# Output job 3 of the first layer: from direct to split weights, its first half begun before the last head

## The diff under test

Job 3 moves from the direct to the split form (`FIRST_O` 4 to 3). Its first eight products (heads 0 and 1) are issued inside the direct jobs' order, after their third head and before their last; its other eight follow the direct jobs. Two chunks change their kind in `OUT_ORDER`, and job 3's direct chunks are gone from the loads' direct part. The three weight slots that opened at the last two output chunks and the first MLP chunk now open at the output chunks `OUT_LAST - 3` to `OUT_LAST - 1`. `split_by`, which says up to which chunk the splits go ahead of each residual, counts from the new `OUT_FIRST`.

```diff
--- before.py
+++ after.py
@@ -73,7 +73,7 @@
 MASK_SLOTS = 3
 MASK_MORE = 4
 PROBS = 3
-FIRST_O, OPEN_O, FIRST = 4, 3, 4
+FIRST_O, OPEN_O, FIRST = 3, 3, 4
 GATE_RAW = 2
 RAW_FIRST, RAW_OUT, RAW_LATE = 8, 3, 3
 TOK = WIN // 2
@@ -100,7 +100,7 @@
 
 
 EARLY = 6
-OUT_ORDER = "DDDSDSSS" "DDD" "DSS" "SSUUU" "FFF" "F" "UUU"
+OUT_ORDER = "DDDSSSSS" "DDD" "SSS" "SSUUU" "FFF" "F" "UUU"
 
 
 def chunk_plan():
@@ -289,7 +289,7 @@
 V_FIRST, V_LAST, UP_FIRST = NTH["w_v", 0], NTH["w_v", RET_HEADS * DV_T - 1], NTH["up0", FIRST]
 OUT_FIRST, OUT_LAST = NTH["w_o", 2 * FIRST_O], NTH["w_o", 2 * KT - 1]
 W_SINCE = {n: slot for slot, n in enumerate(
-    [V_FIRST - KT + 2, V_FIRST - KT + 3, V_FIRST + 2, OUT_LAST - 1, OUT_LAST, UP_FIRST], W_SLOTS)}
+    [V_FIRST - KT + 2, V_FIRST - KT + 3, V_FIRST + 2, OUT_LAST - 3, OUT_LAST - 2, OUT_LAST - 1], W_SLOTS)}
 assert len(W_SINCE) == W_MORE
 W_SPIN, W_TURNS, W_MASKS = list(W_SINCE)[3:]
 
@@ -564,7 +564,7 @@
 
         def split_by(m):
 
-            return (OUT_FIRST + 4, OUT_FIRST + 4, OUT_FIRST + 4, OUT_FIRST + 4, OUT_LAST - 1, UP_FIRST, UP_FIRST + 1, UP_FIRST + 3)[m]
+            return (OUT_FIRST + 4, OUT_FIRST + 4, OUT_FIRST + 4, OUT_FIRST + 6, OUT_FIRST + 8, UP_FIRST, UP_FIRST + 1, UP_FIRST + 3)[m]
 
         def free(job):
             return bank_free[PLACE[job][0]]
@@ -779,13 +779,14 @@
                         release(mm)
                     owed[0] += last[nth[i]] == i
 
-            def t_form(jobs, chunks, right, ready=None, told=False):
-
-
-
-
-                banks, slots = [bank(job) for job in jobs], {}
-                order = [(j, k) for k in range(chunks * KT) for j in range(len(jobs))]
+            def t_form(jobs, chunks, right, ready=None, told=False, half=None):
+
+
+
+
+                banks, slots = [PLACE[job][0] if half == 1 else bank(job) for job in jobs], {}
+                tiles = range(chunks * KT) if half is None else range(half * KT, (half + 1) * KT)
+                order = [(j, k) for k in tiles for j in range(len(jobs))]
                 nth = [k // KT * len(jobs) + j for j, k in order]
                 last = {n: i for i, n in enumerate(nth)}
                 done = (set() if told else {0}) | {last[n - 1] + 1 for n in range(1, len(last))}
@@ -1014,11 +1015,17 @@
             o_order += [(j, k) for j in range(OPEN_O) for k in range(KT, own_heads)]
             o_order += [(j, k) for k in range(own_heads, 2 * KT) for j in range(OPEN_O)]
             o_order += [(j, k) for j in range(OPEN_O, FIRST_O) for k in range(KT, 2 * KT)]
+            def split_heads(m, ready=False, half=None):
+
+                t_form([("o", m)], 2, lambda k: y_split[k // (2 * DV_T)][:, k % (2 * DV_T), :, :],
+                       ready=(lambda k: pe.wait_ge(y_lo, k // DV_T + 1)) if ready else None, half=half)
+
             d_form([("o", m) for m in range(FIRST_O)], 2, lambda k: y[:, k, :], ready=y_ready, order=o_order,
-                   between={2 * KT: lambda: head_mean(RET_HEADS - 1)})
-            for m in range(FIRST_O, KT):
-                t_form([("o", m)], 2, lambda k: y_split[k // (2 * DV_T)][:, k % (2 * DV_T), :, :],
-                       ready=(lambda k: pe.wait_ge(y_lo, k // DV_T + 1)) if m == FIRST_O else None)
+                   between={2 * KT: lambda: head_mean(RET_HEADS - 1),
+                            FIRST_O * own_heads: lambda: split_heads(FIRST_O, ready=True, half=0)})
+            split_heads(FIRST_O, ready=True, half=1)
+            for m in range(FIRST_O + 1, KT):
+                split_heads(m)
 
             part = [None]
```

## The computation

```python
def retention_mixer(x, w_in, gn_g, w_out):
    ...
    o = (o_intra + o_cross.transpose(1, 0, 2, 3, 4)).reshape(B, S, RET_HEADS, RET_DV)
    y = jax.nn.silu(g) * head_layer_norm(o, gn_g)
    return y.astype(x.dtype) @ w_out

def reference(...):
    ...
        x = layer_norm(alpha * x + h, ln_mix_g[i], ln_mix_b[i])
        x = layer_norm(alpha * x + sq_relu_mlp(x, mlp_w1[i], mlp_w2[i]), ln_ffn_g[i], ln_ffn_b[i])
```

## Where the time went without the edit

| | before |
|---|---|
| median of 3 runs | 654.16 us (653.74 to 654.21) |
| profiled execution, its own time | 654.16 us |
| its span on the slowest core | 652.4 us (cores 650.8 to 652.4) |
| TensorE (PE) matmul busy | 646.7 us, 99% |
| VectorE (DVE) busy | 467.8 us, 72% |
| ScalarE (ACT) busy | 340.8 us, 52% |
| DMA | 143.19 MB, mean 219 GB/s |
| granted TensorE clock, all cores | 0.999 to 1.0 |

### Profiler output for the unedited kernel

One profiled execution on the slowest core, in us unless ns is written; L12 is line 12 of the kernel. 1 busy time (PEld: TensorE's weight loads), 2 busy tenths in 40 slices (PEclk: granted clock), 3 DMA queues, 4 the chain that ended last, 5 costly groups with the idle time before them and its releaser, 6 DMA issues.

```text
span 652.4 us, 10132 instructions; the slowest of 8 cores (650.8 to 652.4 us)
## 1 busy us (share of the span) xinstructions
PE 646.7 (99%) x3804; PEld 589.6 (90%) x3804; DVE 467.8 (72%) x711; ACT 340.8 (52%) x544; POOL 60.8 (9%) x76
## 2 busy tenths in 40 slices
PE   9999999999999999999999999999999999999998
PEld 7888888999999999999999999999999657888866
DVE  4584452877628886787788887677277868989897
ACT  5432221366525644445377665555146567678664
POOL 0068461600000000000200000000000000000000
DMA  8957336477721943788789576777297989999970
GB/s 266 309 154 228 109 95 113 122 204 229 223 95 53 270 143 120 234 288 256 199 261 287 167 240 217 244 230 228 67 308 256 333 289 308 342 337 311 345 267 32
DMA packets 40496, 143.19 MB, mean 219 GB/s; under 512 B 4800, under 2 KB 5616, under 8 KB 40448
## 3 DMA queue, kind: packets, MB, share of 16 engines
q1 hardware_dynamic: 38160, 135.55, 65.7%
q0 software_dynamic: 2288, 7.00, 4.6%
HBM read 141.22 MB, written 1.31 MB: 218 GB/s over the span
## 4 chain that ended last, share of the span: by engine, by line
PE 97%; DVE 2%; ACT 0%; issue 0%; DVEq 0%; ACTq 0%
PE ps L800 26%; PE ps L804 12%; PE ps L775 9%; PE ps L817 5%; PE ps L823 5%; PE ps L820 5%; PE ps L965 3%; PE ps L969 3%; PE ps L968 3%; PE ps L946 3%; PE ps L917 3%; PE ps L921 3%; PE ps L922 3%; PE ps L832 3%; PE ps L900 2%; PE ps L904 1%
## 5 line engine op out<-in xcount | busy, mean ns | idle before, releaser
L1304 ACT ACTIVATE wh<-raw 128x1024 fp32r<-128x1024 f32 x108 | 113.2, 1054 | 90.1 <-PE ps L800 59.5
L1687 DVE TENSOR_TENSOR wl<-raw,wh 128x1024 fp32r<-128x1024 f32 x108 | 134.5, 1257 | 28.9 <-ACT wh L1304 28.2
L800 PE MATMUL ps<-xw,wh 128*128 128x384 f32 x384 | 111.0, 361 | 0.0
L804 PE MATMUL ps<-xw,wl 128*128 128x192 f32 x384 | 96.4, 251 | 0.0
L804 PEld LDWEIGHTS ps<-xw,wl 128*128 128x128 f32 x384 | 73.3, 191 | 0.2
L800 PEld LDWEIGHTS ps<-xw,wh 128*128 128x128 f32 x384 | 72.1, 188 | 0.2
L800 PE MATMUL ps<-h,wh 128*128 128x384 f32 x208 | 60.1, 361 | 0.0
L804 PE MATMUL ps<-h,wl 128*128 128x192 f32 x208 | 52.5, 252 | 0.0
L804 PEld LDWEIGHTS ps<-h,wl 128*128 128x128 f32 x208 | 39.7, 191 | 0.0
L800 PEld LDWEIGHTS ps<-h,wh 128*128 128x128 f32 x208 | 39.0, 188 | 0.0
L917 PE MATMUL ps<-xs,wh 128*128 128x512 f32 x80 | 31.8, 397 | 0.0
(11 more groups left out here) (394 smaller groups left out, 1646.8 us busy)
## 6 DMA issues: line engine op xcount, KB each, us to landing
raw<-in_down SPq DMA_DIRECT2D x40, 512.0 KB, 4.9
raw<-in_up SPq DMA_DIRECT2D x31, 512.0 KB, 5.8
raw<-in_w_g SPq DMA_DIRECT2D x16, 512.0 KB, 4.9
raw<-in_x_tok SPq DMA_DIRECT2D x16, 512.0 KB, 5.2
raw<-in_w_v SPq DMA_DIRECT2D x16, 512.0 KB, 4.6
raw<-in_w_q SPq DMA_DIRECT2D x8, 512.0 KB, 10.0
raw_late<-in_up SPq DMA_DIRECT2D x8, 512.0 KB, 8.5
raw<-in_w_o SPq DMA_DIRECT2D x7, 512.0 KB, 11.1
```

What stands on the lines that cost most here:

```text
L800: first = pe.matmul(ps[:, b, 0:2 * WIN], wh[s][:, w], x, start=k == 0, stop=False)
L804: mm = pe.matmul(ps[:, b, WIN:2 * WIN], wl[s][:, w], x[:, 0], start=False, stop=k == chunks * KT - 1)
L1304: act.activation(wh[slot][:], raw[r][:], ACT.Copy).then_inc(raw_hi, 1)
L1687: dv.tensor_tensor(lo, src, hi.bitcast(F32), ALU.subtract).then_inc(raw_lo, 1)
```

## Timing with the edit

New time over old: 1.0179, so slower.

The time went from 654.16 us to 665.81 us: ratio 1.0179, 95% interval 1.0167 to 1.0191, so 11.65 us slower.

What follows compares the result with a forecast made beforehand. The prediction took TensorE's time per output job as the bound: moving job 3 saves 5.21 - 4.58 = 0.63 us, all else adding no wait, so 654.16 - 0.63 = 653.5 us, range 652.7 to 654.4.

Steps and rivals of the forecast that it cites:

- TensorE limits the stretch: From direct to split products, 275.99 to 315.80 us: TensorE waits nowhere; job 3's move saves 5.21 - 4.58 = 0.63 us.
- The last head is reached at 290.7 us: Direct jobs' last head: reached at 290.7 us against 291.0 before, its first y long there, its fourth at 290.48.
- the split weights of job 3 are there: Job 3's first half, inside the direct jobs: its split weights are there by 284.17 us.
- The chunks of the direct jobs' second half are wanted 2.4 us sooner: Direct jobs' second half: weights issued from 276.02 us, 7.5 us to land, wanted at 284.5 instead of 286.9, just met.
- The price of 656.0 us: Three late direct chunks: TensorE waits up to 2.4 us, giving 656.0 us; slower by over 0.2% had chance 0.10.
- I expect no new wait in the stretch: Output jobs' stretch: added splits and addition cause no wait; sooner weight slots hold nothing up, chunks being split well ahead.
- the gain passes whole through the later stages: Later, TensorE-bound stages: the whole 0.63 us saved reaches the end, 654.16 - 0.63 = 653.5 us.
- Both engines have idle time here: ScalarE and VectorE in the stretch: two added weight splits and one more VectorE addition for job 3 bring no new wait.
- The price of a wait is its length: Slower case, direct jobs' late chunks: a TensorE wait of up to 2.4 us adds just 2.4 us to the time.
- The forecast's other side: Strongest slower case, three late direct chunks: 654.16 + 2.4 - 0.6 = 656.0 us; slower by over 0.2% had chance 0.10.

## Looking back

### Why the prediction was wrong

The main cause of the 11.65 us is a raw buffer that the change gave up without naming it. Weights are loaded chunk by chunk into a rotation of raw buffers (slots). The slots opened for the output weights retire at a chunk counted from `FIRST_O`; one chunk earlier means one slot fewer in the rotation, and the loads behind it wait for later chunks to be used. With that slot alone given back the cores that ran at or near full clock came to 652.5 us in the median, against 659.8 for the change and 651.7 for the kernel before. With that slot alone taken from the kernel before, its cores came to 657.5 us.

The steps, one by one:

- **TensorE limits the stretch, and an output job costs it 5.21 us in the direct form and 4.58 us in the split one, so 0.63 us are saved.** Right. With both new waits removed (the slot given back and two of VectorE's splits moved out of the stretch) TensorE went from the first output product to the first one behind them in 39.17 us in place of 39.81, 0.64 less, and the kernel took 653.5 us in place of 654.4 on one chip.
- **The last head is reached at 290.7 us, behind its `y`, and the split weights of job 3 are there.** Right: with the extra waits removed its products began 14.66 us behind the first output product (290.84 - 276.18), as the forecast had it (290.65 - 275.99).
- **The chunks of the direct jobs' second half are wanted 2.4 us sooner, tight but met.** Right in the main: the changed kernel asks for them 8.5 us behind its first output product, against 11.1 before, so 2.6 us sooner, and TensorE waits nowhere among the output jobs. The price of 656.0 us set on that was not paid. It was the wrong load to fear.
- **"I expect no new wait in the stretch", and the bytes loaded stay the same, so the gain passes whole through the later stages.** This step failed. The bytes did stay (143.19 MB), but not their times. The second `ple_w0` chunk went from a slot that a split gives free, with its load issued before 314.5 us, to one that only TensorE's first product behind `up0` gives free, issued at 333.57 us on the slowest core; TensorE waited 3.0 us for it. A chunk of `up0` came late too, ScalarE waited 4.06 us for it in place of 1.75, and TensorE waited 2.9 us for the statistics. The forecast had followed the output chunks to their slots and stopped there, though `FIRST_O` stands in the slot plan and the plan deals the slots for the chunks behind. That is the main part of the miss: 7.3 of the 8.1 us in the median of the cores.
- **"Both engines have idle time here", so two more splits cost nothing.** Wrong: the term was put at nothing, and it measured 1.4 us. VectorE had about 1.6 us left before the layer norm's statistics in the kernel before: the sum that they wait for was ready at 317.26 and they began at 319.11 us, some 0.2 us of which the handing over takes. Two splits at 1.14 us, one addition at 0.39 and a start that comes 0.6 us sooner want 3.3 us. With the slot given back TensorE still waited 1.4 us, on all eight cores. With two splits moved out of the way as well, no wait was left. VectorE was busy for only 72% of the whole span before; but with the slot given back it had, from the third job's residual to the last sum, no pause over 0.24 us.
- **The price of a wait is its length.** The forecast's other side counted it so, and that held on one core and was too little on others. The kernel before less the 0.6 us gained comes to 651.1 us a core. Core 0 of the changed kernel waited 5.3 us in all, kept full clock and took 656.7 us, so it paid the waits and hardly more. The slowest core waited 5.9 us and took 663.7: some 6.7 us more than its waits explain, which is what its mean clock of 0.990 takes from 663.7 us. Its granted clock was 0.50 for 6 us behind each of its two waits. The slowest core sets the time. With idle products put into the waits 26 of 32 spans kept 0.999 or more, against 3 of 36; but the loads stayed late, and the cores came down by only 1.9 us in the median, so this ties the fallen clock to TensorE's standing idle, and is no cure. The Trainium skill says in "TensorE: Matmul & The Clock Gate", section "HAM oscillation — how this bites in real kernels", that waits for loads between bursts of matmuls send the array back to its low clock. The trace of the slowest core agrees, by the 0.50 above; that of core 0 does not, as it waited 2.1 and 3.2 us and stayed at 1.00.

What stays open: why the clock fell on one core and not on another with waits of much the same length, and why, with the idle products in place, the late load took 4.9 us on one core and 8.5 us on another; neither was tried.

### What to carry to other kernels

When a constant changes, look for all plans that are computed from it, and compare for each later load which chunk it waits for; the same bytes through one buffer fewer cost 5.8 us here with nothing else touched. Read idle time of a helping engine only between its added work and the next thing that TensorE needs from it, not over the stretch. And where TensorE is the limit, count a new wait of 2 to 3 us at up to about twice its length: here 5.9 us of waits made the slowest core 12.6 us longer (663.7 against 651.1), and the slowest of eight cores is the one whose clock fell.

### What the runs showed of the hardware

- TensorE's granted clock fell to 0.50 behind waits of 2.9 to 3.0 us on the slowest core, in the same program in which another core waited 2.1 and 3.2 us and kept 1.00. A wait of 1.4 us left it at 1.000 in 22 of 26 spans and not in the other four: on one such core it was 0.50 from 321 to 324 us, right behind that wait, and the core took 654.6 us where others took 652.4 in the median.
- The spread of the cores is a sign of this: 1.6 us before (650.8 to 652.4), 7.0 us after (656.7 to 663.7), with the mean clock falling, in the main, as the span grows.
- At half clock 16 records of `ple_w0` products took 5.46 us, at full clock 32 took 5.20 us, so about twice as long for each.
